# Hybrid decoder step on 8 cores: keys-times-x product moved ahead of the recurrent-branch units and taken by token tile

**Profiler page.** How to read it: one execution, slowest core, us unless ns; L and a number is a source line. 1 busy time by engine, 2 the same in 40 slices (tenths; PEclk the granted TensorE clock), 3 DMA queues, 4 the chain that set the end, 5 groups by cost and what they waited for, 6 DMA issues and landing times.

```text
span 573.9 us, 10690 instructions; the slowest of 8 cores (567.3 to 573.9 us)
## 1 busy us (share of the span) xinstructions
PE 539.8 (94%) x3689; PEld 500.8 (87%) x3689; DVE 307.7 (54%) x555; ACT 271.1 (47%) x441; POOL 73.2 (13%) x70
## 2 busy tenths in 40 slices
PE   7899999998998976999999999999999999999993
PEld 6888999998896876988767889999999999999993
DVE  4979698899898889740324202201224554553011
ACT  3866588888688885431224104100116554543000
POOL 4300234135131126300000000000000000000000
PEclk8899999999999988899999859999999999999997
DMA  8914211001001597520043407999989999998973
GB/s 225 306 39 126 95 47 46 11 37 47 14 38 48 135 342 256 174 88 3 3 160 131 147 2 217 290 290 265 298 280 268 292 266 285 293 291 262 301 259 37
DMA packets 28020, 96.35 MB, mean 168 GB/s; under 512 B 3240, under 2 KB 4968, under 8 KB 27968
## 3 DMA queue, kind: packets, MB, share of 16 engines
q1 hardware_dynamic: 25392, 87.13, 48.8%
q0 software_dynamic: 2000, 6.38, 3.6%
q10 hardware_dynamic: 576, 2.18, 1.2%
HBM read 94.00 MB, written 1.71 MB: 167 GB/s over the span
## 4 chain that ended last, share of the span: by engine, by line
PE 61%; DVE 17%; DMA 7%; issue 6%; ACT 6%; DVEq 1%; ACTq 0%; SPq 0%
PE banks L666 36%; DMA w_raw<-in_w 5%; PE banks L502 5%; PE banks L503 5%; PE banks L504 5%; DVE rg_mult L1446 3%; DVE rg_xc L1289 3%; PE banks L783 3%; DVE rg_i_b L1371 2%; DVE rg_i_b L1441 1%; DVE rg_mult L1419 1%; DMA x_raw<-in_x 1%; ACT L1021 1%; DVE rg_ext L1280 1%; PE banks L807 1%
## 5 line engine op out<-in xcount | busy, mean ns | idle before, releaser
L666 PE MATMUL banks<-xn_own,w_raw 128*128 128x131 f32 (+1 forms) x640 | 85.3, 293 | 10.0 <-DMA w_raw<-in_w 5.8
L666 PEld LDWEIGHTS banks<-xn_own,w_raw 128*128 128x128 f32 x640 | 82.1, 204 | 12.4 <-issue 11.9
L666 PE MATMUL banks<-xn,w_raw 128*128 128x131 f32 x768 | 87.6, 275 | 2.6 <-DMA w_raw<-in_w 2.6
L666 PEld LDWEIGHTS banks<-xn,w_raw 128*128 128x128 f32 x768 | 86.9, 189 | 3.1 <-issue 3.1
L502 PE MATMUL banks<-x_hi,w_hi 128*128 128x348 f32 x192 | 63.5, 331 | 4.6 <-DVE x_lo L1220 4.6
L503 PE MATMUL banks<-x_lo,w_hi 128*128 128x348 f32 x192 | 63.0, 328 | 0.0
L504 PE MATMUL banks<-x_hi,w_lo 128*128 128x348 f32 x192 | 62.7, 326 | 0.0
L666 PE MATMUL banks<-ffn_act,w_raw 128*128 128x129 f32 x384 | 44.0, 274 | 0.0
L666 PEld LDWEIGHTS banks<-ffn_act,w_raw 128*128 128x128 f32 x384 | 43.5, 191 | 0.0
L502 PEld LDWEIGHTS banks<-x_hi,w_hi 128*128 128x128 f32 x192 | 37.2, 193 | 5.8 <-issue 5.3
L503 PEld LDWEIGHTS banks<-x_lo,w_hi 128*128 128x128 f32 x192 | 37.2, 194 | 0.2
(11 more groups left out here) (289 smaller groups left out, 1087.2 us busy)
## 6 DMA issues: line engine op xcount, KB each, us to landing
w_raw<-in_w SPq DMA_DIRECT2D x155, 512.0 KB, 5.7
x_raw<-in_x SPq DMA_DIRECT2D x7, 522.0 KB, 12.8
x_tokens<-in_x_tokens POOLq DMA_DIRECT2D x4, 512.0 KB, 6.6
x_tokens<-in_x_tokens ACTq DMA_DIRECT2D x3, 512.0 KB, 14.3
rg_gate_weights<-in_rg_gates POOLq DMA_DIRECT2D x8, 128.0 KB, 3.4
w_raw<-in_w SPq DMA_DIRECT2D x2, 384.0 KB, 10.2
xn_own<-in_x_own ACTq DMA_DIRECT2D x1, 592.0 KB, 3.9
x_own<-in_x_own POOLq DMA_DIRECT2D x1, 592.0 KB, 11.9
```

The source lines that it names most:

```text
L666: ins = mm(out, blk(raw[s], k, P), rhs(k), start=first and k == 0, stop=last and k == KB - 1)
```

**Starting point.**

| what | value |
|---|---|
| median of 3 runs | 572.8 us (571.25, 572.8, 590.59) |
| profiled execution, time | 575.44 us |
| its slowest core (core 1), span | 573.9 us |
| spans of the cores | 567.3 to 573.9 us, clock 0.953 to 0.968 |
| PE busy | 539.8 us (94%) |
| DVE / ACT / POOL busy | 307.7 / 271.1 / 73.2 us |
| PE busy in 200:210, 210:220, 220:230, 230:240 | 6.57, 8.65, 5.84, 10.00 us |
| granted clock there | 0.93, 0.90, 0.79, 0.87 |
| POOL busy there | 2.75, 6.21, 5.05, 3.42 us |
| granted clock in 320:330, 330:340, 340:360 | 0.74, 0.50, 0.87 |

**Reference program.**

```python
z = einsum(rmsnorm(x) * g, w_in)           # rg_x, rg_y, q, k, v, g_lr, g_out, m_a, m_b
xc = causal_conv4(rg_x)                    # RG-LRU branch: 1024 channels
r, i = sigmoid(xc @ wa + ba), sigmoid(xc @ wx + bx)      # block diagonal, 16 blocks
log_a = -8 * r * softplus(-lam);  a = exp(log_a)
b = sqrt(-expm1(2 * log_a)) * (i * xc);  h[t] = a[t] * h[t-1] + b[t]
ya = (h * gelu(rg_y)) @ w_branch_a
S[n+1] = decay * S[n] + ke.T @ v           # GLA branch: 4 heads, DK 128, DV 256
o = mask(qd @ kd.T) @ v + qd @ S;  yb = (rmsnorm(o) * silu(g_out)) @ w_branch_b
x = x + (sigmoid(m_a) * ya + sigmoid(m_b) * yb) @ w_out
x = x + (gelu(conv3(u_gate)) * conv3(u_val)) @ w_ffn_down
```

**Modification.**

- `kx` for channel blocks 0, 1, 2 runs right after the last key unit, token tile by token tile (9 matmuls per tile, banks 3, 4, 5 accumulate side by side); y(0), y(1), y(2) come after tiles 2, 4, 6. Blocks 3 to 7 follow as before, each followed by y(3) to y(7).
- `x_tokens_lo` is computed by VectorE for all seven tiles; GpSimd does none.
- The recurrence of block 7 is pushed back: its input gate has a buffer of its own (`rg_i_b_last`), and the ScalarE passes over the last x tiles and the VectorE splits stand ahead of the ends of blocks 6 and 7.
- q(1) and q(2) move one place earlier; `keys_x` is eight tiles in three places; the mask load waits for another event.

```diff
-            for t in range(XT_POOL):
-                pool.wait_ge(xth_done, t + 1)
-                nc.gpsimd.tensor_tensor(blk(XTL, t, D), blk(XT, t, D), XTH[t].bitcast(F32), ALU.subtract).then_inc(xtl_pool, 1)
...
@@ TensorE
             suffix(NPT - 2)
+            q(1)
             keys(NPT - 1)
             gate(KB - 2, 0)
             zg(NPT - 1)
-            q(1)
+            q(2)
             gate(KB - 2, 1)
-            q(2)
             q(3)
...
-            for j in range(Y_FIRST):          # Y_FIRST = 5
-                y(j)
+            def kx_step(c, t):
+                return split_mm(banks[:, 3 + c % 3], XTH[t][:, c * P:(c + 1) * P], XTL[:, t * D + c * P:t * D + (c + 1) * P],
+                                blk(KDH, t, QK), blk(KDL, t, QK), t == 0, t == NPT - 1)
+            def kx_first():                   # KX_FIRST = 3, Y_AMONG = (2, 4, 6)
+                pe.wait_ge(ti_done, KB)
+                n = 0
+                for t in range(NPT):
+                    pe.wait_ge(kdl_done, t + 1)
+                    pe.wait_ge(xtl_done, t + 1)
+                    for c in range(KX_FIRST):
+                        ins = kx_step(c, t)
+                        if t == NPT - 1:
+                            ins.then_inc(kx_mm, 1)
+                    if t in Y_AMONG:
+                        y(n)
+                        n += 1
...
-            for c in range(KB):
+            kx_first()
+            for c in range(KX_FIRST, KB):
                 kx(c)
-                if Y_FIRST + c < KB:
-                    y(Y_FIRST + c)
-                if c == 4:
+                if c == KX_FIRST + 2:
                     ke_tokens()
...
+                y(c)
@@ ScalarE
-                if j == KB + 1:
-                    for t in range(3):
-                        tokens_hi(t)
...
-                act.wait_ge(gate_mm, 2 * m + 2)
-                act.wait_ge(scan_done, m)
-                a(view3(it), bB, ACT.Tanh, scale=0.5, bias=d(1, m)).then_inc(ti_done, 1)
+                if m < KB - 1:
+                    act.wait_ge(gate_mm, 2 * m + 2)
+                    act.wait_ge(scan_done, m)
+                    a(view3(it), bB, ACT.Tanh, scale=0.5, bias=d(1, m)).then_inc(ti_done, 1)
...
-                if j == KB + 1:
-                    tokens_hi(3)
-                if m == KB - 2:
-                    tr(KB - 1)
+                if m == KB - 2:
+                    tokens_hi(0)
+                    tokens_hi(1)
+                    tr(KB - 1)
+                    tokens_hi(2)
+                    tokens_hi(3)
+                    act.wait_ge(gate_mm, 2 * KB)
+                    act.wait_ge(rgo_done, KB)
+                    a(view3(it7), bB, ACT.Tanh, scale=0.5, bias=d(1, KB - 1)).then_inc(ti_done, 1)
+                    for t in range(4, NPT):
+                        tokens_hi(t)
                 act.preload_act_table_set(LN_EXP)
...
+            for c in range(KX_FIRST):
+                kx_copy(c)
@@ VectorE
+            def tokens_lo(t):
+                dve.wait_ge(xth_done, t + 1)
+                v.tensor_tensor(blk(XTL, t, D), blk(XT, t, D), XTH[t].bitcast(F32), ALU.subtract).then_inc(xtl_done, 1)
...
                 if j == KB:
                     k_copy(0)
-                    for t in range(4):
+                    k_copy(1)
+                    for t in range(3):
                         keys_split(t)
-                if j == KB + 1:
+                        tokens_lo(t)
+                    input_gate(KB - 1)
+                    k_copy(2)
+                    k_copy(3)
+                    keys_split(3)
+                    tokens_lo(3)
                     y_copy(0)
-                    keys_split(6)
-                    y_copy(1)
-                    for t in range(XT_POOL, NPT):
-                        dve.wait_ge(xth_done, t + 1)
-                        v.tensor_tensor(blk(XTL, t, D), blk(XT, t, D), XTH[t].bitcast(F32), ALU.subtract).then_inc(xtl_dve, 1)
-                    y_copy(2)
...
                 if j == KB:
-                    k_copy(1)
+                    for t in range(4, NPT):
+                        keys_split(t)
+                        tokens_lo(t)
+                        if t == 5:
+                            y_copy(1)
+                if j == KB + 1:
+                    y_copy(2)
```

More of the change, by code:

```diff
@@ L91 @@
 TH = FB // KB
-XT_POOL = 5
 U_N = U_DN + KB * TH
@@ L102 @@
 RING = 5
-Y_FIRST = 5
+Y_AMONG = (2, 4, 6)
+KX_FIRST = 3
 TOKENS_FIRST = 4
@@ L166, in build @@
         rt, it, av, th = (at(n, R0 + TB * (3 + i), T) for i, n in enumerate(("rg_r", "rg_i_b", "rg_a_h", "rg_mult")))
+        it7 = at("rg_i_b_last", R0, T)
         xr = [at(f"x_raw{k}", R0 + TB * k, T) for k in range(7)] + [at("x_raw7", D0, T)]
@@ L171, in build @@
         wlo = [at(f"w_lo{s}", S0 + 8192 * s + 4096, D, F32R) for s in range(2)]
+        KX23 = top[0]
         rbc = new("rms_factor", T)
+        KX01 = top[0]
         glr = new("gla_low_rank", T, F32R, parts=GR)
@@ L196, in build @@
         gwl, gwh = new("rg_gate_weights_lo", 2 * P, F32R), new("rg_gate_weights_hi", 2 * P, F32R)
+        mask = at("causal_mask", top[0] - 4 * 4 * P, P, I32)
         xch, xcl = (at(f"rg_xc_{n}", W0 + RING_RG * 4096 + TB * i, T, F32R) for i, n in enumerate(("hi", "lo")))
@@ L216, in build @@
         KDH, KDL = at("keys_decayed_hi", X0, NPT * QK, F32R), at("keys_decayed_lo", D0, NPT * QK, F32R)
-        KX = at("keys_x", R0 + 3 * TB, KB * QK)
-        mask = at("causal_mask", R0 + TB, P, I32)
+        KX = [at(f"keys_x{c}", (KX01, KX23, R0 + 3 * TB)[min(c // 2, 2)] + 4 * QK * (c if c > 3 else c % 2), QK) for c in range(KB)]
         GA = X0 + KB * QK * 4
@@ L239, in build @@
         XTH = [at(f"x_tokens_hi{t}", o, D, F32R) for t, o in enumerate(
-            [G2 + 4 * D * i for i in range(4)] + [G4, K0 + 4 * D * NPT, R0])]
+            [G2 + 4 * D * i for i in range(4)] + [G4, K0 + 4 * D * NPT, R0 + TB])]
         assert len(XTH) == NPT and 4 * D * (NPT + 1) <= 2 * KB * QK * 4
@@ L295, in build @@
         xnh_done, xnl_done, wvh_done, wvl_done, v_mm = (sem(n) for n in ("xnh_done", "xnl_done", "wvh_done", "wvl_done", "v_mm"))
-        xth_done, xtl_pool, xtl_dve, kdh_done, kdl_done = (sem(n) for n in ("xth_done", "xtl_pool", "xtl_dve", "kdh_done", "kdl_done"))
+        xth_done, xtl_done, kdh_done, kdl_done = (sem(n) for n in ("xth_done", "xtl_done", "kdh_done", "kdl_done"))
         gw_loaded, xcs_done, gws_done = (sem(n) for n in ("gw_loaded", "xcs_done", "gws_done"))
@@ L475, in _ @@
             pool.dma_start(O["rg_last"], rgo).then_inc(stored, 16)
-            for t in range(XT_POOL):
-                pool.wait_ge(xth_done, t + 1)
-                nc.gpsimd.tensor_tensor(blk(XTL, t, D), blk(XT, t, D), XTH[t].bitcast(F32), ALU.subtract).then_inc(xtl_pool, 1)
             pool.wait_ge(late_loaded, 32)
             pool.dma_start(sS, I["gla_state"]).then_inc(late_loaded, 16)
-            pool.wait_ge(ix_done, KB - 1)
-            pool.wait_ge(gate_mm, 2 * (KB - 1))
+            pool.wait_ge(gate_mm, 2 * KB)
             pool.dma_start(mask, I["mask"]).then_inc(mask_loaded, 16)
@@ L704, in y @@
                 unit(U_RGY + j, xn_w, W)
-            for j in range(Y_FIRST):
-                y(j)
-            def kx(c):
[L710 to L715, removed]
-                for t in range(NPT):
[L717 to L725, removed]
+            def kx_step(c, t):
[14 more added lines that the diff above has]
+                        n += 1
+            def kx(c):
+                pe.wait_ge(kx_done, c - 2)
+                for t in range(NPT):
+                    ins = kx_step(c, t)
                 ins.then_inc(kx_mm, 1)
@@ L754, in _ @@
             ke3, kd3, qd3, qs3 = hd(z_t, H), hd(en_t, H), hd(g_t, H), hd(qs_t, H)
-            for c in range(KB):
+            kx_first()
+            for c in range(KX_FIRST, KB):
                 kx(c)
-                if Y_FIRST + c < KB:
-                    y(Y_FIRST + c)
-                if c == 4:
+                if c == KX_FIRST + 2:
                     ke_tokens()
-                if c == 5:
+                if c == KX_FIRST + 3:
                     scores()
-                if c == 6:
+                if c == KX_FIRST + 4:
                     front_scores()
+                y(c)
             pe.wait_ge(A_done, 1)
@@ L782, in front_and_state @@
                 for h in range(H):
-                    ins = mm(banks[:, h, 0:DV], KX[:, k * QK + h * DK:k * QK + (h + 1) * DK], blk(w, h, DV), start=a, stop=z)
+                    ins = mm(banks[:, h, 0:DV], blk(KX[k], h, DK), blk(w, h, DV), start=a, stop=z)
                 ins.then_inc(unit_done[SLOT[u]], 1)
@@ L983, in tokens_hi @@
                 if t == NPT - 1:
-                    act.wait_ge(rgo_done, KB)
+                    act.wait_ge(xcs_done, 2 * KB - 2)
+                    act.wait_ge(ix_done, KB - 1)
                 a(XTH[t], blk(XT, t, D), ACT.Copy).then_inc(xth_done, 1)
@@ L1028, in _ @@
```

(78 more changed lines are left out.)

**Outcome.** The edit cost 0.86% of the run time.

The changed kernel took 576.7 us (median of 5, 575.3 to 578.11) against 572.8 us before: a ratio of 1.0086, with a 95% interval of 1.0052 to 1.012. By the medians it is slower by 3.9 us, by the ratio by 4.9 us, where 5 us less was forecast, and 576.7 us lies outside 562.5 to 572.5 us.

A forecast was written before the change was run, and what follows sets the result against it. TensorE bounds the kernel, held up by VectorE; value stage from 282.7 us to 274 at the earliest, 277.5 to 278 after losses of about 1, 2 and 0.6 us, so 572.8 - 5 = 567.8 us, between 562.5 and 572.5.

The forecast's parts named there:

- tile 4 ready about 1 us late: Token tiles of the keys-times-x product: block 6's recurrence (4 us) on VectorE between tiles 3 and 4 loses about 1 us.
- a way to the other side: First product: late x tiles, block 6 behind them, stall it 8 us more and the clock falls; 577 us, slower given 0.04.
- begin the product at 219 us: Start of the keys-times-x product: TensorE begins at 219 us, after key(3) at about 218.6 us.
- The wait of 0.6 us for the last y copy: Ahead of the value stage: y(7) is now last, and its copy holds that stage up by some 0.6 us.
- 58.5 to 59 us by the forecast: Way from the product's start, forecast at 219 us, to the value stage, forecast at 277.5 to 278 us.
- The 2 us that the fourth channel block was to wait for its bank: kx(3): waits about 2 us, as block 7's and own-token decay functions precede the first keys_x copies on ScalarE.
- the 55.4 us of work: TensorE from key(3) to the value stage: 8 x 4.84 + 8 x 1.79 + 2.4 us for scores and transposes.
- The promised gain: Ahead of the value stage: key(3) copied earlier without GpSimd's low parts; 8.7 us could be had, 5 expected.
- what is won or lost by the value stage is kept to the end: After the value stage: nothing changes, weight loads follow TensorE's progress, so the gain of 5 us should be kept.

**Why the prediction was wrong.**

**The main cause.** The change put VectorE's copy of the first y unit out of its PSUM bank ahead of work that TensorE needs for the next token tile, while TensorE runs that y unit only after three tiles. VectorE stood still 5.4 us for the unit, TensorE then 5.2 us for the tile and 0.9 us more behind the second copy, on every core, and came back at a lowered clock (on the slowest core 0.50 granted from 234.3 to 237 us, the lower of its two levels, 1.2 GHz, after it had stood still for 5.2 us). With nothing but the two copies moved behind the last tile, the value stage began at 276.6 us in place of 285.0 us (mean of the cores), and the kernel took 567.1 and 570.1 us on a chip where the kernel before took 570.4 to 576.4 us. Counted from the first matmul of the product, which takes out when a core got there, the way to the value stage was 66.6 us in the changed kernel, 59.0 us with both copies moved and 65.5 us with only the second moved. So the first copy carries some 6.5 of the 7.6 us.

**The step that failed.** The prediction laid VectorE's durations end to end and had tile 4 ready about 1 us late, with the end of block 6's recurrence between tiles 3 and 4. It gave a cost to the recurrence, but put the copy of y(0), which stands at the same place, at nothing. That copy is 0.3 us of work, but it has to wait for y(0), which by the prediction's own account of TensorE (start at 219 us, 2.1 us a tile, three tiles and a y unit) ends at about 227 us. The durations were about right on both engines (recurrence 4 us forecast, 4.3 us measured; 2.3 us a tile on VectorE, 2.1 us on TensorE), but the two timelines were not held against each other at this semaphore. The 1 us became 6.1 us, and the tile and the y unit behind the wait were slower by about 3 us together (from 234.34 us to 240.93 us, 6.6 us where 2.1 + 1.7 us are normal).

The page PSUM — Partial Sum Buffer of the Trainium skill (section Engine vs sequencer instructions) says that VectorE's queue is strictly first in, first out. The trace agrees: block 6's logarithm and exponential were done at 223.9 us, and VectorE took up the work that needs them at 227.53 us, directly after the copy.

The forecast also named a way to the other side with 577 us, close to the 576.7 us measured: x tiles landing late and block 6 waiting behind them. That this number came out is luck, as the path was another. With ScalarE taking the last x tile after block 6's functions, TensorE still waited 6.0 or 6.1 us for VectorE's low parts, and the way from the first matmul of the product to the value stage stayed at 66.8 us.

**What was right, and what cancelled.** TensorE did begin the product at 219 us as forecast (218.87 us on core 1). The waits ahead of it changed: in the kernel before core 1 waited 4.8 us for weights from 190 us on, and now 2.4 us for weights and 2.5 us, ahead of a gate product, for ScalarE, which takes two x tiles first. The wait of 0.6 us for the last y copy measured 0.79 us. The 1 us lost ahead of tile 4 is about what is left without this circle of waits: with both copies moved TensorE waited 0 to 1.5 us for low parts on seven cores, and 4.0 us on one. The way from the first product matmul to the value stage, 58.5 to 59 us by the forecast, then took 59.0 us (mean), against 66.6 us in the changed kernel. In part that is luck, as two terms cancel. The 2 us that the fourth channel block was to wait for its bank behind ScalarE's functions measured at most 0.3 us: the block began 2.0 us after the y unit ahead of it in the changed kernel, and 1.7 us after it, as other blocks do, with both copies moved. And the 55.4 us of work were too few: core 1, with both copies moved and no wait for low parts, needed 57.6 us, of which 0.8 us was the last wait, so 56.8 us of work. Of this 1.4 us the scores and transposes are 0.8 us: 3.2 us in the chain of the kernel before, where 2.4 us was forecast.

**The promised gain was real.** The forecast took its gain from VectorE being slowed beside GpSimd's subtractions, which made the copy of the last key unit late. This was tested alone: the kernel before with those five subtractions on VectorE had its input gate back at 1.24 us (from 3.38 us) and was 0.8% faster (ratio 0.9919, 0.9892 to 0.9946), although VectorE got 6 us more to do (5 x 1.2 us). So the change contained a gain and lost more than that by the order of two copies. The value stage began at 279.8 us with this part alone and at 276.6 us in the whole change with both copies moved (283.2 us before); these are one execution each on different chips, so that taking the product earlier adds about 3 us is an estimate.

The page SBUF — State Buffer of the Trainium skill (section Who interferes with whom) says that a VectorE instruction with two SBUF inputs contends with a GpSimd instruction that reads SBUF, and that a cast in a two-port mode contends too. The trace agrees: while GpSimd subtracted, the subtraction of 512 columns took 2.67 us and the cast of 512 columns 2.11 us, against 0.69 and 0.42 us elsewhere. Which mode the cast was in the trace does not show.

**The weight stream.** The forecast that what is won or lost by the value stage is kept to the end held in the profiled executions: 1.8 us later at the value stage, 1.8 us longer in the mean span of the cores (570.8 and 572.6 us).

**What stays open.** The two profiled executions differ by 2.7 us in time (575.44 and 578.11 us), the kernels by 4.9 us (ratio 1.0086). The profiled execution of before lay 2.6 us above its median; its core 1 waited 3.7 us for weights after 290 us, that of after 0.7 us. Whether this explains all of the difference was not tested.

**What to carry to other kernels.**

When an engine's program is reordered, walk down the new order and ask of each item, however short, when its input is made and by which item of which other engine; a 0.3 us copy cost 5 us here because its producer stood behind work that waited for this engine. Copies that nobody needs soon belong behind everything that a busy engine is waiting for: with the copies moved, y(0)'s bank was next wanted by y(3), 17 us after y(0) was done. Look then at what remains behind the first wait; here it was ScalarE's late functions of block 6, up to 3.8 us on one core. Moving work from GpSimd to VectorE can gain time even where VectorE is busy, when its instructions are slowed beside GpSimd's: here 6 us more work for VectorE made the kernel 0.8% faster.

**What the runs showed of the hardware.**

While GpSimd ran subtractions of 1024 columns (2.7 us each), VectorE's instructions took this long, against the time without them: a copy of 130 columns 2.12 us (0.23), a cast of 512 columns 2.11 us (0.42), a subtraction of 512 columns 2.67 us (0.69), an input gate of 1044 columns 3.38 us (1.24). Two copies out of PSUM among them were not longer (0.51 us together, and 0.52 us where GpSimd did nothing), nor was the scan of 1044 columns that had begun 0.7 us before GpSimd's first subtraction (2.33 us). For the four that were slowed the cost is much the same, 1.7 to 2.1 us each, whatever their own length; the short ones suffer most, in proportion.

```profile
L479 POOL TENSOR_TENSOR x_tokens_lo<-x_tokens,x_tokens_hi 128x1024 fp32r<-128x1024 f32 x5 | 13.6, 2739 | 16.7 <-ACT x_tokens_hi L986 16.6
```

```profile
213.11 2.33 DVE L1446 TENSOR_TENSOR_SCAN rg_mult<-rg_a_h,rg_i_b 128x1044 f32<-128x1044 f32 x1 [0.17 <-DVE rg_i_b L1443]
215.55 2.12 DVE L1449 COPY h_own<-rg_mult 128x130 f32<-128x130 f32 x1
...
217.65 0.51 DVE L1338 COPY gla_k<-banks 128x148 f32<-128x148 f32 x2
218.09 2.11 DVE L1350 CAST keys_decayed_hi<-keys_decayed 128x512 fp32r<-128x512 f32 x1
220.30 2.67 DVE L1352 TENSOR_TENSOR keys_decayed_lo<-keys_decayed,keys_decayed_hi 128x512 fp32r<-128x512 f32 x1
```

Both fences are of the kernel before on core 1, the groups of 170 to 330 us and VectorE's timeline.

In the changed kernel the 5.2 us in which TensorE stood still had a further cost in its clock: the nine matmuls of tile 4 came 0.43 us apart, where those of tile 3 came 0.23 us apart, and full speed was back with tile 5.
